# Modulation products as native f32, with raw weights stationary

## The diff under test

The modulation units (16 at the start, 24 in the layers) are multiplied as they were loaded: 128x128 blocks of raw f32 weights are stationary and the two f32 conditioning columns move, eight native f32 products a unit, which leaves columns in PSUM. The "turn" items, the row copies, the split conditionings and the rounding of these units are gone; in the layers ScalarE and GpSimd each run a one-column instruction in a modulation unit's place, to keep the count of units. The weights of these units are laid out accordingly.

```diff
-            def mod_product(bank, s, m):
-
-                for c in range(2):
-                    for w in (whi, wlo):
-                        last = mm(bank[0:4, :], cond_s[:, 2 * m + c, :], w[s][:, c * MIX:(c + 1) * MIX],
-                                  start=(m == 0 and c == 0 and w is whi), stop=(m == 3 and c == 1 and w is wlo))
-                return last
-
-            def turn(out):
-
-                for b in range(4):
-                    last = mm(out[:, 2 * b:2 * b + 2], modrow[0:4, b * P:(b + 1) * P], pick[0:4, :], start=True,
-                              stop=True)
-                return last
+            def mod_product(bank, k, m, of):
+
+                pe.wait_ge(raw_loaded[k % NSET], 16 * (k // NSET + 1))
+                for c in range(KC):
+                    last = mm(bank[:, 2 * m:2 * m + 2], raw[k % NSET][:, c * P:(c + 1) * P], cond[:, c, :],
+                              start=(m == 0 and c == 0), stop=(m == of - 1 and c == KC - 1), skip_group_check=True)
+                last.then_inc(w_used, 1)
...
             for m in range(U_MOD0):
-                pe.wait_ge(w_split, m + 1)
-                mod_product(ps[m // 4 % 2], m % NSET, m % 4).then_inc(w_used, 1)
-                if m % 4 == 3 and m > 3:
-                    first_turn(m // 4 - 1)
-            first_turn(U_MOD0 // 4 - 1)
+                mod_product(ps[7], m, m, U_MOD0)
...
-            for m in range(AHEAD):
-                round_unit(0, m)
...
-            for m in range(U_MOD0):
-                k = m + AHEAD
+            for k in range(U_MOD0, U_MOD0 + AHEAD):
                 round_unit(k // NSET, k % NSET)
-                if m % 4 == 1 and m > 4:
-                    first_row(m // 4 - 1)
-            first_row(U_MOD0 // 4 - 1)
...
+                if n in plans[at_].raw_units:
+                    n = 12 * at_ + plans[at_].raw_units.index(n)
+                    act.copy(passed_a[:, n:n + 1], eps[:, 0:1]).then_inc(w_hi, 1)
+                    return
...
+                        nc.gpsimd.memset(passed_p[:, n:n + 1], 0.0).then_inc(w_split, 1)
...
-            each_unit(dve, 0, PER, mod_unit)
...
-            for m in range(PER, U_MOD0):
-                mod_unit(lambda n: 0, m)
...
-            dve.wait_ge(turned0, U_MOD0 // 4)
+            dve.wait_ge(w_used, NSET + U_MOD0)
```

More of the change, by code:

```diff
@@ L119, in sequence @@
     return {
-        "f1": (first + gap if l == 0 else gap[:3] + first + gap[3:]) + rest[:1] + [("turn", 0, 0)] + rest[1:],
+        "f1": (first + gap if l == 0 else gap[:3] + first + gap[3:]) + rest,
         "hd": mods(1)[:3] + parts_of("gr", 0, 2) + parts_of("hf", 0, 2) + mods(1)[3:]
-        + parts_of("hf", 2, 3) + [("turn", 1, 0)] + parts_of("hf", 3, 8) + parts_of("hq", 0, 4)
+        + parts_of("hf", 2, 8) + parts_of("hq", 0, 4)
         + parts_of("hi", 0, 1) + parts_of("hg", 0, 1),
@@ L131, in sequence @@
         "n2": parts_of("bg", 21, 24),
-        "f2": mods(2) + [("turn", 2, 0)],
+        "f2": mods(2),
     }
@@ L138 @@
          "sp": (1,) * 16, "n2": (6, 1, 1)}
-U_HEAD = sum(p[0] != "turn" for p in SEQ[0]["hd"])
+U_HEAD = len(SEQ[0]["hd"])
 GB = 6
@@ L142 @@
 MIXER = [phase for phase in SEQ[0] if phase not in ("f1", "f2")]
-U_IN = [sum(p[0] != "turn" for phase in MIXER for p in s[phase]) for s in SEQ]
+U_IN = [sum(len(s[phase]) for phase in MIXER) for s in SEQ]
 U_MIX = [n + U_BR + U_OUT for n in U_IN]
@@ L154 @@
 MOD_ORDER = (2, 3, 4, 5, 6, 7, 8, 0, 1)
-LOW0 = UW * 5 // 16
 PAR, _n = {}, 0
@@ L210, in build @@
         cond_t = sb("cond_t", [P, KC, 2])
-        cond_s = sb("cond_s", [P, KC, 4], F32R)
-        pick = sb("pick", [P, 2])
+        passed_a = sb("passed_a", [P, 12 * L])
+        passed_p = sb("passed_p", [P, 12 * L])
         bmod0 = sb("bmod0", [P, U_MOD0])
@@ L225, in build @@
         gs = sb("gs", [P, KC, 2])
-        modrow = sb("modrow", [P, MIX])
         bs = sb("bs", [P, KC, 2])
@@ L243, in build @@
         tb, sbf, vb, sq, ht = (tb0, tb1), (sb0, sb1), (vb0, vb1), (sq0, sq1), (ht0, ht1)
-        modrows = (modrow, at("modrow_b", [P, MIX], e0 - 2 * 1536 - 2 * 1536 - 2 * 1536)[0])
         made, e9 = region(e0, *[(f"mrow{i}", [P, D]) for i in range(NM)], ("cnd", [P, 2, D]), ("mprod", [P, D]))
@@ L347, in build @@
         ready = sem("ready")
-        rows0_out = sem("rows0_out")
-        low0 = sem("low0")
-        turned0 = sem("turned0")
         row_loaded = [sem(f"row_loaded{i}") for i in range(NM)]
@@ L431, in build @@
         br_hi = signal("dve", "br_hi")
-        turned = signal("pe", "turned")
         br_a = signal("act", "br_a")
@@ L471, in build @@
         DECAY_BANKS = (0, 7)
-        COST = {"fm": 42, "tm": 42, "mod": 10, "turn": 5}
+        COST = {"fm": 42, "tm": 42, "mod": 10}
         def kind_of(name):
-            return "tm" if name in TM else name if name in ("mod", "turn") else "fm"
+            return "tm" if name in TM else name if name == "mod" else "fm"
         def banks_of(phase, name, b):
@@ L479, in banks_of @@
                 return WIDE[name]
-            if name in ("mod", "turn"):
+            if name == "mod":
                 return (6,)
@@ L507, in number @@
                         item = self.made[name, b]
[L508 to L511, removed]
+                        item[2].append(at_unit)
+                        at_unit += 1
+                        ends = m == (0 if kind == "fm" else 3)
                         self.parts[phase].append((item, m, ends))
@@ L518, in number @@
                 self.made["mod", 2][2][3] = self.UF2 + 7
+                self.raw_units = sorted(u for b in range(3) for u in self.made["mod", b][2])
                 self.first_evac, n = {}, 0
@@ L581, in build @@
         plans = [Plan(l) for l in range(L)]
-        TOTAL["evac"], TOTAL["turned"] = plans[0].evacs, 3
+        TOTAL["evac"] = plans[0].evacs
         def enter(l):
@@ L595, in in_set, with rounded @@
             return (U_MOD0 + k) % NSET
+        def rounded(l, k):
+            return k + l * U_SPLIT[0]
         def unit_split(pe, l, k):
-            pe.wait_ge(w_split, glob(l, k + 1))
+            pe.wait_ge(w_split, rounded(l, k + 1))
         def unit_done(eng, l, k):
@@ L615, in _ @@
         def _(sp):
-            for dst, src in ((cond, ins["cond"]), (lb_in, ins["hg_lb"]), (bmod0, ins["bmod0"]),
-                             (pick, ins["pick"])):
+            for dst, src in ((cond, ins["cond"]), (lb_in, ins["hg_lb"]), (bmod0, ins["bmod0"])):
                 sp.dma_start(dst[tuple(slice(None) for _ in dst.shape)], src).then_inc(cond_loaded, 16)
@@ L684, in low @@
                                         ALU.subtract).then_inc(w_split, 1)
[L686 to L690, removed]
             for l in range(L):
@@ L693, in unit @@
                 def unit(i, k):
-                    pool.wait_ge(w_hi, glob(l, i(1) + (k + 1)))
+                    pool.wait_ge(w_hi, rounded(l, i(1) + (k + 1)))
                     low(in_set(k), width(l, k))
@@ L698, in _ @@
                                      (my().UD2, U_DOWN)):
+                    for k in [k for k in my().raw_units if first <= k < first + count]:
+                        each_unit(pool, first, k - first, unit)
+                        pool.wait_ge(w_hi, rounded(l, k + 1))
+                        n = 12 * l + my().raw_units.index(k)
+                        nc.gpsimd.memset(passed_p[:, n:n + 1], 0.0).then_inc(w_split, 1)
+                        first, count = k + 1, first + count - (k + 1)
                     each_unit(pool, first, count, unit)
@@ L706, in _ @@
                 pe.sem_inc(w_used, 1)
-            pe.wait_ge(cond_loaded, 16 * 4)
-            pe.wait_ge(start_v, 2)
+            pe.wait_ge(cond_loaded, 16 * 3)
+            pe.wait_ge(ready, 3)
             def block_product(out, k, xh, xl, chunks, start, stop):
@@ L778, in gap @@
                         u = item[2][part] + (U_SPLIT[l] if j == 2 else 0)
-                        unit_split(pe, l, u)
-                        mod_product(ps[6], in_set(u), part).then_inc(w_used, 1)
+                        mod_product(ps[6], glob(l, u), part, 4)
                 if j == 0 or j == 2 and N_F2[l]:
@@ L813, in ffn @@
                 else:
-                    (gap, part, _), (gap_turn, _, _) = my().parts["f2"][3:]
+                    (gap, part, _), = my().parts["f2"][3:]
                     project(l, gap, part)
@@ L817, in ffn @@
                     each_unit(pe, u0 + 5, 4, at_gate)
-                    project(l, gap_turn, 0)
                     each_unit(pe, u0 + 9, U_GU - 8, at_gate)
@@ L845, in project @@
                             pe.wait_ge(signal_, n + passed(signal_))
-                if kind == "turn":
-                    pe.wait_ge(evac, my().first_evac["mod", what[1]] + 1 + passed(evac))
-                    turn(ps[banks[0]][:, 0:8]).then_inc(turned, 1)
+                u = units[part]
+                if kind == "mod":
+                    mod_product(ps[banks[0]], glob(l, u), part, 4)
```

(53 more changed lines are left out.)

## What the kernel has to compute

```python
mod_ctx = jnp.einsum('d,lde->le', jax.nn.silu(c_ctx), w_mod) + b_mod
mod_lat = jnp.einsum('bd,lde->lbe', jax.nn.silu(c), w_mod) + b_mod[:, None]
...
def _layer(x, mod, p, states):
    sh1, sc1, g1, sh2, sc2, g2, sh3, sc3, g3 = jnp.split(mod, N_MOD, axis=-1)
    x = _layernorm(ALPHA * x + 0.5 * g1 * _swiglu(_modulate(x, sh1, sc1), ...), ...)
    y, new_states = _token_mixer(_modulate(x, sh2, sc2), p, states)
    x = _layernorm(ALPHA * x + g2 * y, ...)
    x = _layernorm(ALPHA * x + 0.5 * g3 * _swiglu(_modulate(x, sh3, sc3), ...), ...)
```

## The kernel as it stood

| | |
|---|---|
| median of 3 runs | 2288.08 us (2284.51 to 2289.41) |
| profiled execution's own time | 2282.55 us |
| its span | 2280.8 us |
| TensorE matmul busy | 2154.3 us (94%) |
| VectorE busy | 1378.4 us (60%) |
| GpSimd busy | 1178.3 us (52%) |
| ScalarE busy | 902.7 us (40%) |
| granted TensorE clock, mean | 0.981 |
| chain that ended last | PE 81%, DVE 8%, ACT 5%, issue 3% |

### Profiler output for the unedited kernel

How to read it: one execution, slowest core, us unless ns; L and a number is a source line. 1 busy time by engine, 2 the same in 40 slices (tenths; PEclk the granted TensorE clock), 3 DMA queues, 4 the chain that set the end, 5 groups by cost and what they waited for, 6 DMA issues and landing times.

```text
span 2280.8 us, 32352 instructions
## 1 busy us (share of the span) xinstructions
PE 2154.3 (94%) x12346; PEld 2060.3 (90%) x12346; DVE 1378.4 (60%) x2133; ACT 902.7 (40%) x1376; POOL 1178.3 (52%) x500
## 2 busy tenths in 40 slices
PE   4999998999999998999999999899998999999997
PEld 1899998879989998999989999897898899899997
DVE  4488776765565575786147779694747447554422
ACT  4423227332544526332263222644344462533222
POOL 5555556533343555655556555564424346475552
PEclk8899999999999999999999999999999999999998
DMA  7455674422333334665445668543322333344432
GB/s 283 139 196 196 217 243 138 128 76 83 95 94 97 102 120 139 199 198 158 127 139 185 203 200 273 169 134 94 92 85 84 110 93 111 103 151 125 127 119 69
DMA packets 95730, 324.68 MB, mean 142 GB/s; under 512 B 11120, under 2 KB 17392, under 8 KB 95088
## 3 DMA queue, kind: packets, MB, share of 16 engines
q1 hardware_dynamic: 88272, 313.06, 43.2%
q10 hardware_dynamic: 7328, 9.83, 1.3%
HBM read 318.65 MB, written 4.20 MB: 142 GB/s over the span
## 4 chain that ended last, share of the span: by engine, by line
PE 81%; DVE 8%; ACT 5%; issue 3%; POOL 1%; DMA 1%; SPq 0%; DVEq 0%; ACTq 0%; POOLq 0%
PE ps L716 21%; PE ps L718 21%; PE ps L717 21%; PE ps L866 2%; PE ps L867 2%; PE ps L868 2%; PE ps L917 2%; ACT x L1304 1%; ACT whi L1228 1%; PE ps L1152 1%; PE ps L1153 1%; PE ps L1154 1%; POOL wlo L683 1%; PE ps L1129 1%; ACT ht L1271 1%
## 5 line engine op out<-in xcount | busy, mean ns | idle before, releaser
L683 POOL TENSOR_TENSOR wlo<-raw,whi 128x1024 fp32r<-128x1024 f32 (+2 forms) x496 | 1178.0, 2385 | 1064.5 <-ACT whi L1228 1040.8
L1228 ACT CAST whi<-raw 128x1024 fp32r<-128x1024 f32 (+1 forms) x496 | 511.9, 1037 | 844.4 <-DMA raw<-in_w_f 423.9
L716 PE MATMUL ps<-h_hi,whi 128*128 128x384 f32 x2176 | 736.3, 338 | 13.7 <-DVE vb L1833 5.5
L718 PE MATMUL ps<-h_hi,wlo 128*128 128x384 f32 x2176 | 730.1, 336 | 0.0
L717 PE MATMUL ps<-h_lo,whi 128*128 128x384 f32 x2176 | 730.0, 335 | 0.0
L716 PEld LDWEIGHTS ps<-h_hi,whi 128*128 128x128 f32 x2176 | 410.8, 189 | 20.9 <-POOL wlo L683 8.6
L717 PEld LDWEIGHTS ps<-h_lo,whi 128*128 128x128 f32 x2176 | 410.8, 189 | 1.0 <-issue 1.0
L718 PEld LDWEIGHTS ps<-h_hi,wlo 128*128 128x128 f32 x2176 | 410.5, 189 | 0.0
L1812 DVE SCALAR_TENSOR_TENSOR mprod<-mrow,ps 128x1024 f32<-128x1024 f32 x208 | 253.3, 1218 | 7.4
L716 PE MATMUL ps<-act_hi,whi 128*128 128x384 f32 x704 | 235.8, 335 | 3.6 <-DVE vb L1833 3.6
L718 PE MATMUL ps<-act_hi,wlo 128*128 128x384 f32 x704 | 235.2, 334 | 0.0
(11 more groups left out here) (303 smaller groups left out, 2659.6 us busy)
## 6 DMA issues: line engine op xcount, KB each, us to landing
raw<-in_w_f SPq DMA_DIRECT2D x192, 512.0 KB, 3.6
raw<-in_w_in SPq DMA_DIRECT2D x152, 512.0 KB, 3.6
mrow<-in_w_row SPq DMA_DIRECT2D x104, 512.0 KB, 4.5
raw<-in_w_down SPq DMA_DIRECT2D x64, 512.0 KB, 3.6
raw<-in_w_down SPq DMA_DIRECT2D x32, 384.0 KB, 3.3
raw<-in_w_branch SPq DMA_DIRECT2D x24, 512.0 KB, 3.5
raw<-in_w_mod SPq DMA_DIRECT2D x16, 512.0 KB, 5.6
raw<-in_w_out SPq DMA_DIRECT2D x16, 512.0 KB, 3.6
```

The lines of the kernel that those rows point to most:

```text
L683: nc.gpsimd.tensor_tensor(wlo[s][:, 0:w], raw[s][:, 0:w], whi[s][:, 0:w].bitcast(F32), ALU.subtract).then_inc(w_split, 1)
L716: mm(out, hi_, xh[:, xc, :], start=start and n == 0, stop=False)
L718: last = mm(out, lo_, xh[:, xc, :], start=False, stop=stop and n == len(chunks) - 1)
L1228: act.copy(whi[s][:, 0:w], raw[s][:, 0:w]).then_inc(w_hi, 1)
```

## Forecast, written ahead of the run

TensorE, busy 94% of the span, was taken as the bound, so time moves only where its queue moves. 2288 less 8 (opening) plus 3 (layers) gave 2283, with small things 2282 us; range 2272 to 2306.

## On the chip

The kernel now needs 1.0% more time.

The changed kernel takes 2308.8 us (median of 5 runs, 2304.43 to 2316.59), against 2286.18 us before (median of 5): 1.0102 times the time, 95% interval 1.0079 to 1.0125. It is slower by 1%. The profiled execution of after was its slowest, 2316.59 us.

What follows compares the result with a forecast made beforehand.

Steps and rivals of the forecast that it cites:

- The cost of a unit: Each modulation unit: eight native f32 products at 0.21 us each should take 1.7 us instead of 0.93, 0.8 us more.
- The opening: First 16 units: two at 3.4 us, fourteen at 1.7; first gate product at 46.5 us instead of 56.25, gain about 8.
- The layers: 24 units inside the layers add 19 us, some 6 hidden, less GpSimd waits and six turns: net about 3 us more.
- The waits that were to go: In the layers, 4.3 us of waits for GpSimd and six turns with their waits, about 1 us each, disappear.
- The other side: Two-column products may not raise or keep TensorE's clock: gates begin near 70 us, 2303 us in all; chance of slower 0.38.

## Review

### Why the prediction was wrong

The forecast was 2282 us, a little faster, with a range of 2272 to 2306; the kernel takes 2308.8 us, 22.6 us slower than before. The main cause is TensorE's clock. The native f32 products with two moving columns leave TensorE at 1.2 GHz in the opening and bring it down to 1.2 GHz in the layers; with 128 columns moving in the same products (the two conditionings repeated 64 times; apart from that only the places of the results differ) the kernel took 2270.17 us, 38.6 us less.

- **The cost of a unit.** Forecast: 1.7 us instead of 0.93, from the column sums at 0.21 us a product. Right at the higher clock: the first unit at the first layer norm took 1.70 us. At the lower clock a unit takes 3.3 to 3.4 us.
- **The opening.** Forecast: two units at half speed, then fourteen of 1.7 us, and the first gate product at 46.5 us instead of 56.25, a gain of about 8 us. This is the step that failed: no row stood behind only two units at half speed. All 16 ran at half speed, 54.75 us in one piece, and the first gate product came at 71.15 us, 14.9 us later than before. The rest of the step was sound: with 128 columns moving, the units took 31.14 us and the first gate product came at 48.61 us, 7.6 us earlier than before.
- **The layers.** Forecast: about 3 us more in all. With the opening of before put back, the changed layers cost 11.8 us. This step failed too: the sum took the clock as high throughout. In the trace it falls within or between the modulation products: the first group of four took 11.1 us to the next gate product (10.6 before, 8.9 with 128 columns), the first layer norm from its first unit to the next gate product 10.5 us (8.0 before, 9.3 with 128 columns). The gate products behind them then start 0.32 us apart instead of 0.17 for about 5 us, which loses another 2.3 us each time. Over these six places (the first group and all five layer norms, each with 300 products behind it) the traces give 388.5 us as changed, 377.1 before and 365.3 with 128 columns: 23.2 us for the clock in the layers, where the medians gave 25.2. When the clock falls differs from one execution to another: with 128 columns in the opening only, the same first group of two-column products took 8.9 us, not 11.1, as the clock fell 5.5 us into it (72.3 us) instead of 2.6 (92.5 us).
- **The waits that were to go.** Right: the modulation products no longer wait for GpSimd (4.3 us before), nor for rows to be copied and turned. With 128 columns these savings show: the six places cost 11.7 us less than before (365.3 against 377.1), not 3 us more. Part of that is clock as well: before, a 3.8 us wait for GpSimd inside the first group stood ahead of 9.3 us at half clock (80.2 to 89.5 us), which the run with 128 columns does not have.
- **The other side.** The prediction named two-column products that fail to raise or keep the clock as its strongest way to lose, with the gates from near 70 us and 2303 us in all, and gave slower 0.38. That is what happened, with the gates from 71.15 us; its size was 6 us short. The trace of before held no long stretch of two-column products, so it could not decide this.

The Trainium skill, page "TensorE: Matmul & The Clock Gate", Part 1 on the clock gate, says that the lower clock is the default and that activity releases it. The trace agrees on the default: from the first product on the opening ran at the lower clock, and gate products stayed 0.32 us apart up to 75.45 us, 0.17 after. In the same part the Trainium skill says that the gate is set by how busy the engine has lately been; here the profile showed the engine busy without a gap for 54.75 us at the lower clock. The measurement decides: the busy share of a profile does not tell which clock is granted.

What stays open: two executions of one kernel differ by up to 14 us, so the medians split the loss between opening and layers less sharply than the traces do: 10.2 us came back with the opening of before put back, 13.5 with 128 columns in the opening only, where the traces of the openings alone show 14.2 and 22.5. Outside the opening and the six places the traced executions differ as well: that with 128 columns everywhere (2277.14 us) lost about 14 us there to the traced one of before (2282.55 us), and why is not shown.

### What to carry to other kernels

A product that streams very few columns is priced at both clocks, and so is the work behind it: the same f32 product cost 0.21 us at 2.4 GHz and 0.43 us at 1.2 GHz, and the gate products behind it ran at half speed for some 5 us. Where a product costs nearly the same with few moving columns as with many, more of them can pay: repeating the two conditionings to 128 columns cost 0.01 us a product at the higher clock and brought 38.6 us. The busy share of TensorE is read together with its clock: here it rose from 94% to 96% while the mean clock fell from 0.981 to 0.970, and the kernel lost 22.6 us.

### What the hardware showed that was not expected

TensorE's clock fell while the profile showed the engine busy without a gap: granted 1.00 from 89.9 to 92.3 us and 0.50 from 92.5 us on, amid two-column products; with 128 columns in the same place it was 1.00 throughout.

A native f32 product cost almost as much with two moving columns as with 128 at the same clock: a unit of eight took 1.70 us against 1.78 us (336.32 to 338.10); at the lower clock both came 0.43 us a product.

The clock column shows 1.00 until the clock first changes in a trace: in the changed kernel it reads 1.00 from 0 to 56.25 us, where the products came 0.43 us apart. For the opening it tells nothing; the spacing of equal products does.
